# A mixer pass with its statistics and small operations moved: reciprocals into the scan, gate product on GpSimd, queries and unit keys in two steps

## The diff under test

It alters the order in the mixer's pass and four buffers:

- *Two steps at the junction.* `unit_keys` is split: the unit keys go ahead of the last `u` of the scan, the rates (`unit_rates`) stay behind it. `scaled_queries` is split: the context half of the first product comes ahead of `outputs` and releases PE's chunk 0, the rest (`late_queries`) comes behind `outputs` and releases chunk 2. PE's `mean` moves behind the scores of chunk 1, `variance` behind those of chunk 3. Banks 2 and 4 swap places in `SCB` (n = 1 and 6), since bank 2 still holds the last outputs; chunk 1 waits for these to be read (`o`).
- *Group norm.* `centred` moves behind the masks of chunk 1, ACT's square behind the first `packed`. The two reciprocals go into the scan: one behind the last of the inverse's copies, one behind the first `u`. Root, reciprocal and normalised values have buffers of their own, in a tile (`tmpa`) that is free at this time; bonus values alternate between two buffers.
- *Gate.* ACT copies the gate values out of PSUM (`gate_values`, behind the fourth level copy), and POOL makes the gate product. POOL's `normalised` and `gated` come behind the masks of latent scores and the first DMA issues. DVE's copy of a pass's outputs waits for the gate product of the pass before (`y`).
- *Small operations.* Chunk decays, bonus values and the next pass's parameter column come behind the last step of the inverse.

The pieces stand in this order: the bank table; POOL's loop over the passes; ACT's pass and its inverse; on DVE the queries, the inverse, the scan and the junction; PE's inverse.

```diff
-        SCB = [7, 2, 6, 0, 1, 3, 4, 7, 2, 6, 1, 3, 4, 7, 2, 6]
+        SCB = [7, 4, 6, 0, 1, 3, 2, 7, 4, 6, 1, 3, 4, 7, 2, 6]
...
             for i in range(HEADS):
                 x = Pass(0, i)
-                if i:
-                    normalised(x.last())
                 bonus_rows(x)
                 if i + 1 < HEADS:
                     shifted_rows(x.next())
                 masked_late(x)
                 load_gate_up(x)
+                if i:
+                    normalised(x.last())
+                    gated(x.last())
...
             def body(x, first, last):
+                packed(x, 0)
                 if not first:
                     deviation_squares(x.last())
-                packed(x, 0)
...
                 for k in range(NT_DVE):
                     level_values(x, k)
+                    if k == 3 and not first:
+                        gate_values(x.last())
...
             def scaled_queries(x):
                 for d in range(2):
+                    ins = V.tensor_tensor(rw["kx"][:, d, 0:2, 0, :], two(rw["kk"][:, 0:SEQ]), rw["ep"][:, d, 0:2, EX[d]:EX[d] + P], ALU.mult)
+                    if d == 0:
+                        steps.link(ins)
+                ins.then_inc(W["prod"], 1)
+
+            def late_queries(x):
+                for d in range(2):
                     ep = rw["ep"][:, d, :, :]
-                    steps.inc(V.tensor_tensor(rw["kx"][:, d, :, 0, :], four(rw["kk"][:, :]), ep[:, :, EX[d]:EX[d] + P], ALU.mult))
+                    steps.inc(V.tensor_tensor(rw["kx"][:, d, 2:4, 0, :], two(rw["kk"][:, SEQ:TOK]), ep[:, 2:4, EX[d]:EX[d] + P], ALU.mult))
...
                 for c in range(3):
                     mask_scores(x, c)
-                    if c == 0 and not first:
+                    if c == 1 and not first:
                         centred(x.last())
                 masked(x, 0)
                 mask_scores(x, 3)
                 for k in range(NS):
                     if k:
                         masked(x, k)
-                    if not first:
-                        if k == 1:
-                            group_scale(x.last(), 0)
-                            group_scale(x.last(), 1)
-                        elif k == 7:
-                            dve.wait_ge(W["nb"], x.n(1))
-                            gated(x.last())
-                    if k == 8:
-                        chunk_decays(x)
-                    elif k == 9:
-                        bonus_values(x)
-                        if not last:
-                            current(x.next())
+                chunk_decays(x)
+                bonus_values(x)
+                if not last:
+                    current(x.next())
...
                 turned_blocks(x, 1)
+                if not first:
+                    group_scale(x.last(), 0)
...
                 for c in range(4):
+                    if c == 3 and not last:
+                        unit_keys(x.next())
...
+                    if c == 0 and not first:
+                        group_scale(x.last(), 1)
...
                         dve.wait_ge(W["o_ps"], x.n(2, 1))
+                        if not first:
+                            dve.wait_ge(W["y"], x.n(1, 1))
                         V.tensor_copy(rw["o"][:, :], ps[:, 2, 0:SEQ]).then_inc(W["o"], 1)
...
                 if not last:
-                    unit_keys(x.next())
+                    unit_rates(x.next())
                     scaled_keys(x.next(), 0)
                     scaled_keys(x.next(), 1)
+                    scaled_queries(x.next())
                 outputs(x)
                 if not last:
-                    scaled_queries(x.next())
+                    late_queries(x.next())
...
                 for c in range(4):
-                    if c == 0 and not first:
+                    scores(x, c, first)
+                    if c == 1 and not first:
                         mean(x.last())
-                    scores(x, c, first)
-                    if c == 2 and not first:
-                        variance(x.last())
+                if not first:
+                    variance(x.last())
```

More of the change, by code:

```diff
@@ L1198, in corner_out, with inverse @@
                                      ps[own_half(1), GB[b], 0:4 * HB].rearrange("p (i c s) -> p i c s", c=2, s=HB), ACT.Copy).then_inc(W["off_a"], 1)
-            def inverse(x):
+            def inverse(x, first):
                 corners(x, 0)
@@ L1246, in body @@
                     deviation(x.last())
-                inverse(x)
+                inverse(x, first)
                 scan(x, last)
@@ L1407, in unit_keys, with unit_rates @@
                 steps.wait()
-                steps.link(V.scalar_tensor_tensor(out=rw["kk"][:, :], in0=rw["k"][:, :], scalar=cur[:, C_KK:C_KK + 1],
+                steps.inc(V.scalar_tensor_tensor(out=rw["kk"][:, :], in0=rw["k"][:, :], scalar=cur[:, C_KK:C_KK + 1],
                                                   in1=t12[:, 0, :], op0=ALU.mult, op1=ALU.mult))
+            def unit_rates(x):
+                steps.wait()
                 kkb = rw["kk"][:, :].rearrange("p (o t) -> p o t", o=1).to_broadcast([P, 2, TOK])
@@ L1548, in inverse, with scan @@
                 turned_blocks(x, 1)
-            def scan(x, last):
+                if not first:
+                    group_scale(x.last(), 0)
+            def scan(x, first, last):
                 for c in range(4):
+                    if c == 3 and not last:
+                        unit_keys(x.next())
                     dve.wait_ge(W["u_ps"], x.n(4, c + 1))
@@ L1593, in body @@
                 inverse(x, first, last)
-                scan(x, last)
+                scan(x, first, last)
                 if not last:
-                    unit_keys(x.next())
+                    unit_rates(x.next())
                     scaled_keys(x.next(), 0)
                     scaled_keys(x.next(), 1)
+                    scaled_queries(x.next())
                 outputs(x)
                 if not last:
-                    scaled_queries(x.next())
+                    late_queries(x.next())
             p0, p7 = Pass(0, 0), Pass(0, HEADS - 1)
@@ L1624, in rwkv_dve @@
             scaled_queries(p0)
+            late_queries(p0)
             body(p0, True, False)
@@ L1852, in inverse @@
                     elif k == 8:
-                        bonus(x)
+                        bonus(x, first)
                 update(x, NS - 2)
```

47 lines of the change are left out of this document (29 added, 18 removed).

## What the kernel has to compute

```python
def step(S, inp):                     # one token, one head; run forwards and backwards
    w_t, k_t, v_t, kk_t, a_t = inp[:5]
    S = (S * w_t[:, :, None, :]
         - einsum('bhvk,bhk->bhv', S, kk_t)[..., None] * (kk_t * a_t)[:, :, None, :]
         + v_t[..., None] * k_t[:, :, None, :])
    return S, einsum('bhvk,bhk->bhv', S, inp[5])

def rwkv7_readout(o, s, rw):
    mu = mean(o, -1); var = mean(square(o - mu), -1)
    y = (o - mu) * rsqrt(var + GN_EPS) * gn_w + gn_b
    bonus = sum(sum(s['r'] * kd * r_k, -1) for kd in s['k']) * s['v']
    y = y + bonus
    g = sigmoid(s['glo']) @ g_up
    return y.reshape(...) * g
```

## The kernel as it stood

| what | value |
|---|---|
| median of 3 runs | 3161.82 us (3156.88 to 3166.26) |
| profiled execution | 3165.77 us, span 3164.0 us |
| busy share of the span | PE 94%, DVE 67%, ACT 40%, POOL 12% |
| mean TensorE clock granted | 0.977 |
| the eight passes | from about 741 to 1242 us of the span |
| start of the last `u` addition of the first seven passes | first 795.49, second 856.78, third 918.08, seventh 1164.64 us |

### Its profile

The page is one execution under the profiler, slowest core; times in us unless marked ns, Lnnn a source line. Parts: engine busy times, 40 slices in busy tenths (PEclk is TensorE's granted clock), DMA queues, the critical chain, the costliest instruction groups (busy, mean ns, idle before and its releaser), DMA issues.

```text
span 3164.0 us, 53057 instructions
## 1 busy us (share of the span) xinstructions
PE 2982.1 (94%) x22382; PEld 2447.6 (77%) x22382; DVE 2125.2 (67%) x2600; ACT 1280.8 (40%) x1587; POOL 372.2 (12%) x535
## 2 busy tenths in 40 slices
PE   5899999878889987999999999999889999999999
PEld 2588987636777776788888888899757888888887
DVE  3677766476776775578778878669955655555554
ACT  1322221165455553434343434356543433334342
POOL 1000000003344332012212121000000000000000
PEclk9799999998999997999999999999989999999999
DMA  9976987791000032678888888745425665555654
GB/s 336 352 274 230 318 293 269 275 362 65 13 13 14 23 69 82 205 257 289 296 281 302 282 298 287 243 160 187 135 82 161 190 197 189 194 187 187 195 177 133
DMA packets 306028, 640.80 MB, mean 203 GB/s; under 512 B 19036, under 2 KB 23938, under 8 KB 303586
## 3 DMA queue, kind: packets, MB, share of 16 engines
q1 hardware_dynamic: 269280, 529.94, 49.6%
q0 software_dynamic: 28384, 94.76, 9.1%
q10 hardware_dynamic: 8128, 12.72, 1.1%
HBM read 623.81 MB, written 13.40 MB: 201 GB/s over the span
## 4 chain that ended last, share of the span: by engine, by line
PE 71%; DVE 13%; DMA 8%; issue 4%; ACT 3%; ACTq 0%; SPq 0%; DVEq 0%
PE ps L465 40%; PE ps L504 11%; PE ps L506 6%; DMA line<-in_ada_w_dram 3%; DMA raw<-in_ada_w_dram 3%; PE ps L484 2%; DVE line L2047 2%; DMA late<-in_ada_w_dram 2%; DVE split_lo L442 1%; PE ps L2572 1%; DVE rw_mt L1467 1%; DVE rw_mb L1464 1%; PE ps L1914 1%; PE ps L1866 1%; PE ps L402 1%
## 5 line engine op out<-in xcount | busy, mean ns | idle before, releaser
L442 DVE TENSOR_TENSOR split_lo<-raw,split_hi 128x2048 fp32r<-128x2048 f32 (+1 forms) x372 | 849.2, 2285 | 468.7 <-ACT split_hi L430 461.2
L430 ACT ACTIVATE split_hi<-raw 128x2048 fp32r<-128x2048 f32 x368 | 701.4, 1911 | 1086.2 <-PE ps L465 760.8
L504 PE MATMUL ps<-xa,split_hi 128*128 128x512 f32 x2048 | 722.4, 398 | 4.2 <-ACT xa L663 4.2
L506 PE MATMUL ps<-xa,split_lo 128*128 128x256 f32 x2048 | 573.7, 280 | 0.0
L504 PEld LDWEIGHTS ps<-xa,split_hi 128*128 128x128 f32 x2048 | 385.9, 188 | 98.3 <-ACT xa L663 4.5
L506 PEld LDWEIGHTS ps<-xa,split_lo 128*128 128x128 f32 x2048 | 387.5, 189 | 0.2
L465 PE MATMUL ps<-split_hi,hT_hi 128*128 128x512 f32 x992 | 387.1, 390 | 0.0
L465 PE MATMUL ps<-split_hi,hT_lo 128*128 128x512 f32 x992 | 386.0, 389 | 0.0
L465 PE MATMUL ps<-split_lo,hT_hi 128*128 128x512 f32 x992 | 386.0, 389 | 0.0
L465 PEld LDWEIGHTS ps<-split_hi,hT_hi 128*128 128x128 f32 x992 | 186.2, 188 | 40.2 <-issue 1.8
L465 PEld LDWEIGHTS ps<-split_hi,hT_lo 128*128 128x128 f32 x992 | 186.2, 188 | 38.9
(11 more groups left out here) (432 smaller groups left out, 4657.7 us busy)
## 6 DMA issues: line engine op xcount, KB each, us to landing
raw<-in_mlp_w_dram SPq DMA_DIRECT2D x256, 1024.0 KB, 5.5
raw<-in_ada_w_dram SPq DMA_DIRECT2D x64, 1024.0 KB, 9.0
raw<-in_mix_in_w_dram SPq DMA_DIRECT2D x48, 1024.0 KB, 5.7
raw<-in_conv_pw_w_dram SPq DMA_DIRECT2D x48, 1024.0 KB, 5.2
gate<-in_ada_w_dram SPq DMA_DIRECT2D x172, 256.0 KB, 4.9
line<-in_ada_w_dram POOLq DMA_DIRECT2D x171, 256.0 KB, 4.9
late<-in_ada_w_dram POOLq DMA_DIRECT2D x85, 256.0 KB, 5.0
tmpa<-in_ada_w_dram SPq DMA_DIRECT2D x84, 256.0 KB, 4.8
```

Of the source, the lines that this page charges most:

```text
L430: nc.scalar.activation(split_hi[:, c, :, 0:n], raw[:, c, :, 0:n], ACT.Copy).then_inc(hi_done, 1)
L442: nc.vector.tensor_tensor(split_lo[:, c, :, 0:n], raw[:, c, :, 0:n], split_hi[:, c, :, 0:n], ALU.subtract).then_inc(lo_done, 1)
L504: pe.matmul(ps[:, base + j, :], split_hi[:, c, kk, j * P:(j + 1) * P], both, start=(k == 0), stop=False, skip_group_check=True)
L506: mm = pe.matmul(ps[:, base + j, 0:SEQ], split_lo[:, c, kk, j * P:(j + 1) * P], xa_hi[:, k, :], start=False, stop=(k == KT - 1), skip_grou ...
```

## Timing with the edit

Run time went down by 0.65%.

The changed kernel takes **3140.6 us**, median of four runs (3137.35 to 3141.35), against 3159.35 us (3156.72 to 3166.26) of the kernel before on the same chip: a ratio of 0.9935 with a 95% interval of 0.9920 to 0.9951, that is 15 to 25 us of 3159. On another chip, six runs gave 3139.41 us (3133.72 to 3144.76) and a ratio of 0.9932 [0.9914, 0.9950]. The forecast was 3144 us within 3134 to 3155, faster.

What follows compares the result with a forecast made beforehand. PE was taken to bound the mixer's passes, in waits alternating with DVE and ACT. Seven junctions 17.2, eighth pass 2.8, value shift -1.8 gave 18 us: profiled 3165.8 to 3147.7, forecast 3144 us as median, range 3134 to 3155.

Steps and rivals of the forecast that it cites:

- Junction: From last u to first mask: unit keys moved ahead, later queries overlapping PE's chunk 0; first mask 1.4 us earlier.
- Late copy as the next wait: Chunk 3's first score, in bank 4, waits for ACT's first late copy; only 0.3 of 1.4 us left at the opening.
- PE as the bound before update 2: PE works without a gap for 6.35 us from the first opening, so update 2 starts 1.6 us earlier.
- rival (a): PE does not become the bound before update 2; the whole pause goes, 5.9 us a pass, 3121 us; chance 0.07.
- little more than half: Before update 2: the removed DVE pause of 1.24 + 1.68 us is worth little more than half of itself.
- Update 9: In the inverse's steps, update 9 follows the bonus matmul and starts 2.45 us earlier than before, junction included.
- Value shift: In the scan, DVE's value shift meets POOL's moved instructions; cost between nothing and 1.0 us a pass, taken as 0.3.
- Rival (b): POOL holds the value shift (1.0 us) and the inverse's first masks (0.5) each pass; 3152 us, chance 0.15.
- Eighth pass: Beyond 2.45, update 9's wait and length shrink as POOL's masks no longer hold the chunk decays: 1.98 + 0.79 = 2.8 us.
- First pass: No statistics to make; loses some of chunk 3's wait, wins part of the chunk decays: 0 within 0.9 us either way.

Runs made afterwards that it cites:

- one release: The changed kernel, but PE's chunk 0 waits for all queries again: passes of 59.38 us against 58.49, 3152.77 us in one run.
- The other bank: The changed kernel with banks 2 and 4 exchanged for chunk 3 (n = 12 and n = 14): passes of 57.90 us, median 3127.65 us, ratio 0.9907.
- the gates in its place: The changed kernel with PE's two gate matmuls moved from behind update 1 to ahead of chunk 3: passes of 57.59 us, median 3128.63 us, ratio 0.9897.
- POOL shifted: The changed kernel with three extra POOL instructions (1.9 us, spare tile) ahead of the bonus rows: passes of 58.49 us, 3136.39 us in one run.
- the repeat: The changed kernel itself, timed again on another chip beside the kernel before: median 3139.41 us, ratio 0.9932.

## Review

### Why the prediction was right, and where its sizes were off

All positions below are us behind the third junction's last `u`. The prediction's times are put on that scale by taking 918.08 off.

| place | before | predicted | after |
|---|---|---|---|
| first mask | 8.45 | 7.07 | 7.04 |
| ACT's packing of the first half | 11.55 | 9.77 | 9.80 |
| chunk 3's first score | 12.59 | 11.92 | 11.95 |
| opening of the first half | 14.82 | 14.52 | 14.51 |
| update 2 | 22.49 | 20.87 | 20.68 |
| update 8 | 30.89 | 28.92 | 28.80 |
| update 9 | 33.18 | 30.72 | 30.51 |

- **Junction, 1.4 us: measured 1.41.** The runs with one release and with the unit keys put back took 0.89 and 0.86 of a pass back, each for its own reason.
- **Late copy as the next wait, 0.3 of the 1.4 left: measured 0.31.** This was the step with most in it: chunk 3's first group shares bank 4 with chunk 2's, and its wait of 1.07 us ends with ACT's copy. The other bank showed 0.59 us of it to be on the path, the gates in its place 0.90.
- **PE as the bound before update 2, gain 1.6: measured 1.81.** PE's row of work took 6.17 us, where the prediction took 6.35 from the earlier trace rows: from the first opening to update 0 it is 0.95 us instead of 1.06, and update 2 starts 0.62 us behind the last gate matmul, which the prediction counted to its end, 0.69. The run with the reciprocals put back, 0.92 and not 2.9, is why rival (a), in which the whole pause is won, falls. The prediction's words "little more than half" for the pause's worth are not its own sum: 1.3 of 1.24 + 1.68 is less than half, and 0.92 is a third.
- **Update 9, gain 2.45: measured 2.67.** Nearly all of the 0.22 is there at update 2 already.
- **Value shift, cost 0.3 a pass: measured 0.** This term was mis-sized. The two held instructions grew by 0.83 - 0.49 and 1.10 - 0.75, together 0.69 us, less than the 1.20 us of idle time behind them, of which 0.48 is left. The prediction had given half of the gap away to meetings, but it had both numbers to see that one meeting of half an instruction fits. Rather than losing 0.3 between update 9 and the next last `u`, the pass won 0.14 there (33.18 to 61.30 before, 30.51 to 58.49 after); 0.07 of that lies between the start of PE's last solved product and the last `u`, and goes again when the unit keys are put back; the other 0.07 lies between PE's first product with the inverse and the first `u`, and its cause is open. With it the pass gained 2.67 + 0.14 = 2.81 where 2.45 - 0.3 = 2.15 was forecast. Rival (b), full price at both meetings, falls. That the masks were not held at all was luck, since the prediction did not work out where in POOL's instructions they would begin; but the run with POOL shifted shows that 1.0 us of holding costs the pass nothing.
- **Eighth pass, 2.45 + 2.8 = 5.25: measured 8.6 between the two profiles.** Up to update 9 the gain is 4.66 us (35.17 to 30.51 behind the seventh's last `u`), of 2.45 + 1.98 = 4.43 forecast: the 2.67 of every pass and 1.99 of the idle 2.49. No chunk decay was held there: all six took 0.51 us. From update 9 to PE's first product with the finished inverse it is another 1.25 us, in a stretch that ran at a granted clock of 0.71 before and at 1.00 after; for this 0.79 was taken, from update 9 alone. The last 2.66 us come behind that, 2.28 of them between the scan's third `u` and its last, and they too go with the clock, as the next rows show.
- **First pass, 0 within 0.9: 0.6 longer in the profile, 0.3 shorter in the repeat.** From the start of DVE's last scaled keys to the last `u` it took 53.58 us before, 54.19 after and 53.26 in the repeat of the change. It began 0.77 us earlier in the span after (741.14 instead of 741.91), which hides the 0.6 in the table's first row.

For the eighth pass, busy time by stretch (columns as in the earlier trace rows) before:

```profile
1195.00:1200.00 5.00, 2.00 (x40) 1.50 (x40) 4.97 (x11) 0.97 (x2) 4.30 (x4) 0.95 0.04 13
1200.00:1205.00 5.00, 5.00 (x129) 5.00 (x128) 1.36 (x3) 2.17 (x4) 0.00 (x0) 0.71 0.04 7
...
1220.00:1230.00 10.00, 8.93 (x67) 7.45 (x68) 1.98 (x6) 0.38 (x1) 0.00 (x0) 0.50 0.01 2
```

and after:

```profile
1190.00:1195.00 5.00, 3.63 (x43) 3.29 (x43) 1.13 (x4) 0.39 (x2) 1.12 (x2) 1.00 0.01 2
1195.00:1200.00 5.00, 5.00 (x54) 4.27 (x54) 1.13 (x4) 0.00 (x0) 0.00 (x0) 0.69 0.01 3
...
1205.00:1210.00 5.00, 3.32 (x14) 1.69 (x12) 1.01 (x3) 0.42 (x1) 0.00 (x0) 0.50 0.00 0
```

Before, the granted clock fell to 0.71 right behind PE's pause ahead of update 9 (2.00 of 5 us busy), recovered, and stood at 0.50, the lower level of 1.2 GHz, from 1220, 9.3 us before the last `u` at 1229.32. After, update 9 runs at full clock (1.00, from 1176.8 to 1186), and the fall to 0.69 comes in the scan's third chunk; at 0.50 it stands from 1205 only, 2.2 us behind the last `u` at 1202.80. What the change brings here varies by run: from seventh last `u` to eighth it was 64.68 us before, 56.53 after, and 58.05 to 58.10 in the run with POOL shifted and the repeat of the change, whose other passes are the same.

**The sum.** Six passes 16.9, the eighth up to update 9 4.7: 21.5 us without first pass, clock and disturbance, beside 18 forecast, and inside both intervals (15 to 25, and 16 to 27 us of 3159). The medians differ by 3159.35 - 3140.60 = 18.75 us; the two profiled executions differ by 25.6, since the one before was a long one. The forecast's 3144 was high by 3.4 us: 2.5 of that is that the median before came out at 3159.35 and not at 3161.82, from which it was counted. That the gain of the medians fits the 18 to less than a us is in part luck, since the runs do not resolve so little. The passes do, and by them the 18 was about 3.4 too small: 1.8 for the value shift and 6 x 0.36 = 2.2 for the passes, and 0.6 less for the eighth (4.66 up to update 9, where 5.25 was counted with the clock).

### What to carry to other kernels

When a pause is taken out, look for what is late next and count to that: here 1.4 us at the junction left 0.3 at the next opening, where the new order had a copy by ACT in the way, and a pause of 2.9 us on DVE was worth 0.9, because PE had work for the rest. A wait that remains is a place for work that the waiting engine owes later: the gate matmuls put into PE's 1.07 us gave 0.90 us a pass more. A held instruction costs only what goes beyond the idle time behind it, so write the two numbers side by side before giving it a price.

### What the runs showed of the hardware

How long POOL held a DVE mask went by POOL's instruction and by when the mask began. The mask is 128x512, both its inputs lie in SBUF, and it takes 0.68 to 0.69 us alone. (POOL's spans in the profile are rough, but all passes agree.)

| POOL's instruction | its us | mask began into it by | mask took | run |
|---|---|---|---|---|
| two inputs, 128x256 | 0.73 | 0.12 | 1.16 | the change, first pass |
| two inputs, 128x256 | 0.72 | 0.29 | 0.98 | POOL shifted |
| two inputs, 128x512 | 1.04 | 0.22 | 1.37 | POOL shifted |
| two inputs, 128x512 | 1.04 | 0.55 | 1.04 | one release, second pass |
| one input, 128x512 | 1.56 | 0.22 | 1.02 | one release |
| one input, 128x512 | 1.56 | 0.41 | 0.82 | another bank |
| one input, 128x512 | 1.56 | 1.09 | 0.69 | the change |

In each of the three kinds the held masks ended at one distance from POOL's start: 1.27 to 1.28, 1.59, and 1.23 to 1.24 us. That is as if the mask had been free to run 0.6, 0.9 and 0.55 us after POOL's start, ahead of POOL's own end in all three and far ahead of it with one input. The prediction cites the Trainium skill ("SBUF — State Buffer", section "SBUF: two separate sides") for an exclusive lock that blocks the loser for the whole instruction. One-input instructions read SBUF too, and that they hold the mask agrees with it; the length does not: the mask of 1.02 us ended 0.32 us before the POOL instruction that held it.

The holding goes both ways: POOL's addition of the bonus took 0.72 us before and 1.04 beside the value shift. A DVE instruction with one input in SBUF and a scalar column was stretched as well, 0.83 instead of 0.49 us.
